# Hybrid decoder layer on 8 cores: inputs two pairs ahead, weights loaded ahead, last copy by columns, squares paired on GpSimd

## The diff under test

It has four parts. (1) `inputs` of a pair is issued two pairs ahead of `outputs`, and `earlier_inputs` of the next chunk one pair sooner. (2) Six of the ten weight blocks are loaded, and three copied to bf16, ahead of the last chunk's pairs; the other copies are spread as 3, 2, 1, 1 instead of 3, 3, 3, 1. (3) The last chunk's copy to bf16 is divided between ScalarE and VectorE by columns (1024 and 1032 of all 128 partitions) instead of by partitions (96 and 32), and ScalarE runs one small sigmoid at the phase's end. (4) GpSimd adds the squares of two steps, and TensorE sums each pair once; there are four square buffers instead of two, and the sum row is copied after the fourth instead of the second gate of the next group.

```diff
@@ pe, scan phase
             inputs(4 * k)
+            inputs(4 * k + 1)
             for q in range(4 * k, 4 * k + 4):
-                if q % 4 < 3:
-                    inputs(q + 1)
-                elif k < 3:
+                if q % 4 < 2:
+                    inputs(q + 2)
+                elif q % 4 == 2 and k < 3:
                     earlier_inputs(k + 1)
                 outputs(q)
@@ pe, GLU
-        def square_sum(k):
-            c, m = divmod(k, 4)
-            e.wait_ge(*at("gsq", k))
+        def square_sum(p):
+            c, m = divmod(p, 2)
+            e.wait_ge(*at("gsum", p))
             if m == 0 and c > 0:
                 e.wait_ge(*at("gms", c - 1))
-            e.matmul(ps[2][0:1, 0:8 * GC[c][1]], ones, sq2[k % 2][:, 0:8 * GC[c][1]], start=(m == 0), stop=(m == 3)).then_inc(*up("gss", k))
+            e.matmul(ps[2][0:1, 0:8 * GC[c][1]], ones, sq2[2 * p % 4][:, 0:8 * GC[c][1]], start=(m == 0), stop=(m == 1)).then_inc(*up("gss", p))
-        for k in range(22):
+        for k in range(24):
             if k < 20:
                 glu(k)
-            if k >= 2:
-                square_sum(k - 2)
+            if k >= 4 and k % 2 == 0:
+                square_sum(k // 2 - 2)
@@ act, scan phase
+            if i == 2:
+                e.wait_ge(*at("pre", (3, 7, 1)))
...
+        def half_by_tokens():
+            for i in range(4):
+                e.wait_ge(*at(f"y_in{i}", 12 + i))
+            e.activation(ybq[3][:, 0:1024].rearrange("p (j t) -> p j t", t=8), by_token(z3)[:, 0:128, :], AF.Copy).then_inc(*up("y_bf", "last"))
...
+            if k == 3:
+                for i in range(3):
+                    gate_weights(i)
             for q in range(4 * k, 4 * k + 4):
...
                 if q >= 12:
-                    for i in range(3 * (q - 12), min(10, 3 * (q - 12) + 3)):
+                    for i in ((3, 4, 5), (6, 7), (8,), (9,))[q - 12]:
                         gate_weights(i)
-        by_tokens(e, 3, 0, 96)
+        half_by_tokens()
+        e.activation(gs[0][:, 0:2], scalars, AF.Sigmoid).then_inc(*up("sig", "table"))
@@ act, GLU
-            if k >= 2:
-                e.wait_ge(*at("gss", k - 2))
-            e.activation(sq2[k % 2][:, 0:n], gs[k % 3][:, 0:n], AF.Square, scale=512.0 ** -0.5).then_inc(*up("gsq", k))
+            if k >= 4:
+                e.wait_ge(*at("gss", k // 2 - 2))
+            e.activation(sq2[k % 4][:, 0:n], gs[k % 3][:, 0:n], AF.Square, scale=512.0 ** -0.5).then_inc(*up("gsq", k))
@@ dve, end of the scan phase
-        by_tokens(e, 3, 96, 128)
+        for i in range(4):
+            e.wait_ge(*at(f"y_in{i}", 12 + i))
+        e.tensor_copy(ybq[3][:, 1024:8 * NJ].rearrange("p (j t) -> p j t", t=8), by_token(z3)[:, 128:NJ, :]).then_inc(*up("y_bf1", "last"))
@@ dve, GLU
-            e.wait_ge(*at("gss", 4 * c + 3))
+            e.wait_ge(*at("gss", 2 * c + 1))
...
-            if k % 4 == 1 and k > 4:
+            if k % 4 == 3 and k > 4:
                 sums(k // 4 - 1)
@@ pool, GLU
             e.tensor_copy(mixS[:, m, 8 * j0:8 * (j0 + nb)], gs[k % 3][:, 0:8 * nb]).then_inc(*up("mix_s", k))
+            if k % 2:
+                e.wait_ge(*at("gsq", k))
+                a, b = (sq2[(k - 1 + i) % 4][:, 0:8 * nb] for i in range(2))
+                e.tensor_tensor(a, a, b, ALU.add).then_inc(*up("gsum", k // 2))
@@ sp, scan phase
-        for i in range(3):
+        for i in range(6):
             gate_weights(i)
         for q in range(12, 16):
...
-            for i in range(3 * (q - 11), min(10, 3 * (q - 11) + 3)):
+            for i in ((6, 7, 8), (9,), (), ())[q - 12]:
                 gate_weights(i)
```

More of the change, by code:

```diff
@@ L49, in last @@
         return 1 if self.known is None else self.known.n[name]
-SEMS = """consts memo w_in0 w_in1 w_in2 w_in3 w_in4 w_in5 w_vec w_pool x_in0 x_in1 x_in2 sq ln rstd hn hn_tp hnT u_acc u_out
+SEMS = """sig gsum consts memo w_in0 w_in1 w_in2 w_in3 w_in4 w_in5 w_vec w_pool x_in0 x_in1 x_in2 sq ln rstd hn hn_tp hnT u_acc u_out
 z_tp z_act z_vec z_edge acc rope_in0 rope_in1 rope_a rope_b rope_add v_out v_tiles
@@ L66 @@
 PH_C = ("arg ang sin absv cos decay coef bu_pre pre swap state st_copy bu rot_v rot_sum scan rot y_acc y_out gelu "
-        "g_out y_in y_in0 y_in1 y_in2 y_in3 y_bf y_bf1 w_glu w_out").split()
-PH_D = ("glu gate gated gsq gss gms gcol gstd grs mix_s proj res res_sq res_std "
+        "g_out y_in y_in0 y_in1 y_in2 y_in3 y_bf y_bf1 w_glu w_out sig").split()
+PH_D = ("glu gate gated gsq gsum gss gms gcol gstd grs mix_s proj res res_sq res_std "
         "res_rstd res_hn res_tp hn2T hs_out0 hs_out1 hs_out2 hs_out3").split()
@@ L292, in build_program @@
     wglub = bf("wglub", 4 * 512).rearrange("p (c n) -> p c n", c=4)
-    sq2 = [f32("sq20", 416)]
+    sq2 = [f32(f"sq2{i}", 416) for i in range(2)]
     top[0] = R_T + 4096
     wstD.append(f32("wstD2", 1024))
-    sq2.append(f32("sq21", 416))
+    sq2 += [f32(f"sq2{i}", 416) for i in range(2, 4)]
+    assert top[0] <= R_T + 6144
     top[0] = R_K
@@ L890, in act @@
                 if k > 0 and q % 4 == 1:
-                    by_tokens(e, k - 1, 0, 128)
+                    by_tokens(e, k - 1)
                 if q >= 12:
-                    for i in range(3 * (q - 12), min(10, 3 * (q - 12) + 3)):
+                    for i in ((3, 4, 5), (6, 7), (8,), (9,))[q - 12]:
                         gate_weights(i)
-        by_tokens(e, 3, 0, 96)
+        half_by_tokens()
+        e.activation(gs[0][:, 0:2], scalars, AF.Sigmoid).then_inc(*up("sig", "table"))
         for s in PH_C:
@@ L1451, in pool, with by_tokens @@
             e.tensor_tensor(actT[:, fc, t0:t0 + n], accg[k % 3][:, 0:n], accv[k % 3][:, 0:n], ALU.mult).then_inc(*up("act_out", k))
[L1453 to L1464, removed]
+    def by_tokens(e, k):
+        e.wait_ge(*at("y_in", k))
+        e.activation(ybq[k].rearrange("p (j t) -> p j t", t=8), by_token(yrow[k]), AF.Copy).then_inc(*up("y_bf", k))
     def sp(e):
```

## The computation

```python
def s5_ssm(u, ...):                       # 32 groups of 16 channels, 64 complex states each
    bu = jnp.einsum('gpc,blgc->blgp', b_bar, u)
    _, states = lax.associative_scan(combine, (a, bu), axis=1)
    y = jnp.einsum('gcp,blgp->blgc', c_c, states).real + d_skip * u
    return y
...
        y = jax.nn.gelu(s5_ssm(u, ...))
        ssm = y * jax.nn.sigmoid(y @ w_glu[i] + b_glu[i])
        mix = jnp.concatenate([rms_norm(attn, g_attn[i]), rms_norm(ssm, g_ssm[i])], axis=-1)
        h = h + mix @ w_out[i]
        h = h + conv_ffn(rms_norm(h, ln2_g[i]), w_up[i], conv_w[i], conv_b[i], w_down[i])
```

## Baseline

| what | us |
|---|---|
| median of 3 executions | 1383.2 (1381.93 to 1462.84) |
| the profiled execution's own time | 1379.93 |
| its span, slowest core (6) | 1378.4 |
| spans of the 8 cores | 1365.7 to 1378.4 |
| granted TensorE clock, mean of each core | 0.873 to 0.882 |

### One profiled run, no edit

How to read it: one execution, slowest core, us unless ns; L and a number is a source line. 1 busy time by engine, 2 the same in 40 slices (tenths; PEclk the granted TensorE clock), 3 DMA queues, 4 the chain that set the end, 5 groups by cost and what they waited for, 6 DMA issues and landing times.

```text
span 1378.4 us, 20772 instructions; the slowest of 8 cores (1365.7 to 1378.4 us)
## 1 busy us (share of the span) xinstructions
PE 1013.6 (74%) x6004; PEld 504.4 (37%) x6004; DVE 911.0 (66%) x1425; ACT 658.4 (48%) x1317; POOL 327.4 (24%) x243
## 2 busy tenths in 40 slices
PE   1696678677778742332317896999999999969997
PEld 0353334334434431121101343554444444424443
DVE  2573366587988748878835596688888888833322
ACT  2784313356767844554155354555555555521111
POOL 1411333243330010000002000455545455410000
PEclk9998898888989985555558998899999999989999
DMA  5952211321111203213452164232222332123232
GB/s 161 313 177 87 77 47 33 92 74 33 48 46 63 68 26 49 51 11 61 107 166 65 57 239 180 92 123 106 93 92 92 113 117 92 62 77 122 92 123 92
DMA packets 47119, 131.65 MB, mean 96 GB/s; under 512 B 13832, under 2 KB 18568, under 8 KB 43792
## 3 DMA queue, kind: packets, MB, share of 16 engines
q1 hardware_dynamic: 47008, 130.32, 29.6%
HBM read 107.67 MB, written 20.99 MB: 93 GB/s over the span
## 4 chain that ended last, share of the span: by engine, by line
DVE 36%; PE 35%; issue 13%; DMA 6%; ACT 6%; SPq 2%; DVEq 1%; ACTq 0%; POOL 0%; POOLq 0%
PE psum L769 11%; DVE accg L1365 10%; DVE accv L1365 10%; PE psum L531 5%; PE psum L564 5%; DMA xt<-xw 4%; PE psum L727 3%; DVE mx L1038 2%; PE psum L759 2%; ACT hnb L781 1%; ACT hnT L795 1%; DMA gs<-Zp 1%; ACT pbf L802 1%; DVE xr L1338 1%; PE psum L518 1%
## 5 line engine op out<-in xcount | busy, mean ns | idle before, releaser
L759 PE MATMUL psum<-hn2T,wub 128*128 128x412 bf16 (+1 forms) x1760 | 336.8, 338 | 13.0 <-POOL wub L1435 9.6
L759 PEld LDWEIGHTS psum<-hn2T,wub 128*128 128x128 bf16 x1760 | 160.1, 97 | 189.5 <-issue 82.7
L1365 DVE SCALAR_TENSOR_TENSOR accg<-psum,cw_s,accg 128x410 f32<-128x410 f32 (+1 forms) x220 | 141.8, 645 | 46.5 <-DVE accv L1365 18.1
L531 PE MATMUL psum<-winu,hnT 128*128 128x512 bf16 x512 | 134.9, 411 | 41.1 <-ACT hnT L795 38.2
L769 PE MATMUL psum<-wdb,actT 128*128 128x512 bf16 x704 | 153.9, 382 | 12.8 <-POOL actT L1451 12.8
L1365 DVE SCALAR_TENSOR_TENSOR accv<-psum,cw_s,accv 128x410 f32<-128x410 f32 (+1 forms) x220 | 141.8, 645 | 32.1 <-DVE accg L1365 19.5
L1451 POOL TENSOR_TENSOR actT<-accg,accv 128x410 bf16<-128x410 f32 (+1 forms) x110 | 116.3, 1057 | 169.1 <-DVE accv L1365 161.7
L960 ACT ACTIVATE accg<-accg 128x410 f32<-128x410 f32 (+1 forms) x110 | 60.0, 545 | 146.8 <-DVE accg L1365 146.8
L781 ACT ACTIVATE hnb<-xt 128x1024 bf16<-128x1024 f32 x64 | 68.0, 1063 | 81.6 <-DMA xt<-xw 81.5
L769 PEld LDWEIGHTS psum<-wdb,actT 128*128 128x128 bf16 x704 | 69.2, 98 | 97.3 <-issue 15.6
L795 ACT ACTIVATE hnT<-psum 128x1024 bf16<-128x1024 bf16 x64 | 65.3, 1020 | 73.4 <-PE psum L518 72.9
(11 more groups left out here) (221 smaller groups left out, 1628.4 us busy)
## 6 DMA issues: line engine op xcount, KB each, us to landing
xt<-xw SPq DMA_DIRECT2D x64, 512.0 KB, 4.1
wus<-wup SPq DMA_DIRECT2D x22, 1024.0 KB, 6.6
wds<-wdown SPq DMA_DIRECT2D x22, 512.0 KB, 4.5
xr<-xo SPq DMA_DIRECT2D x16, 512.0 KB, 3.9
hs<-xr SPq DMA_DIRECT2D x16, 512.0 KB, 2.6
hr<-hs SPq DMA_DIRECT2D x16, 512.0 KB, 4.1
out<-ob SPq DMA_DIRECT2D x16, 512.0 KB, 2.9
wst<-win SPq DMA_DIRECT2D x15, 512.0 KB, 8.2
```

Source lines behind the costliest of these rows:

```text
L531: ins = e.matmul(ps[u_bank(t)], h[:, dc, t % 8, :], winu[:, dc, :], start=(dc == 0), stop=(dc == 7))
L759: ins = e.matmul(ps[(2 * k + gv) % 8][:, 0:n + 2], wub[fc % 2][:, dc, gv * 128:(gv + 1) * 128], hn2T[:, dc, t0:t0 + n + 2], start=(dc == 0 ...
L1365: e.scalar_tensor_tensor(a, ps[(2 * k + gv) % 8][:, 1 - i:n + 1 - i], cw3[:, ch, 1 - i:2 - i], a, ALU.mult, ALU.add).then_inc(*up("tap", ( ...
```

## Expected

Between about 530 and 774 us one chain of VectorE, a drain through DMA, then TensorE was taken to set the time. Savings of 14.3 + 8 + 1.8 + 4 = 28 us gave 1355 us, range 1345 to 1368.

## On the chip

New time over old: 0.9853, so faster.

| | before | after |
|---|---|---|
| median, us | 1382.6 (1381.39 to 1462.84, 4 executions) | 1362.8 (1359.9 to 1404.81, 4 executions) |
| ratio, 95% interval | | 0.9853 (0.9826 to 0.988) |
| spans of the 8 cores in the profiled execution | 1365.7 to 1378.4 | 1350.6 to 1360.0 |

What follows compares the result with a forecast made beforehand.

Steps and rivals of the forecast that it cites:

- the first part: Scan: input matmuls issued two pairs ahead close VectorE's waits of 2.24 and 1.45 us before rotations; 14.3 us with chunk ends.
- another outcome: Drain's DMA round trips stay slow and GpSimd's sums delay gates: about 18 us, 1365 us; within 2% was given 0.48.
- the chunk ends: Scan: a last pair's output matmuls stop queuing behind those of the earlier windows, about 1 us more.
- The drain step: Last y to GLU: weights loaded earlier free the last GELU, 8 of 12 us; halving the last copy, 1.8 us.
- the divided copy: Drain: the last copy, 3.66 us on 32 partitions, becomes two halves side by side, 1.8 us.
- The GLU step: GLU loop: half the square sums go, freeing 8 us; TensorE's wait for the later sum row leaves 4 us.
- the next bound: GLU loop: with half the square sums gone, ScalarE's sigmoid and square bound a step at about 1.2 us.

## Review

### Why the prediction was right in its direction and range, and too high by 8 us

The forecast of 28 us had three parts: 14.3 us from the scan, 9.8 from the drain behind it (last y to first GLU matmul) and 4 from the GLU loop. In stages, averaged over the eight cores, 17.0, 3.5 and -0.3 us came, and 1.3 us were lost in the column matmuls behind the loop. Only the first part held. That 1362.8 us lies well inside the range of 1345 to 1368 is in part luck: the scan gave more than forecast and covered some of what the other two missed. The prediction also named another outcome, 18 us and 1365 us, should the DMA round trips of the drain stay slow and GpSimd's sums hold up the loop; both did, and 20 us came.

**The main cause of the gain** is that the input matmuls of a pair go ahead of the output matmuls of earlier pairs. It took 17.0 us from the scan (132.6 to 119.6 us in three chunks, 39.3 to 35.4 in the last); alone it made the kernel 14.6 us faster, with a ratio of 0.9894 (0.9869 to 0.9919), against 20 us for the whole change. The step was right, the term too small. It added the two waits of VectorE in a chunk, 2.24 and 1.45 us, to 13.3 us, and gave about 1 us to the chunk ends together. The waits vanished as reckoned (the last chunk, which has no end of this kind, gained 3.9 us), but each of the first three ends gave about 1.1 us, since the last y no longer waits 1.11 to 1.42 us behind 24 matmuls of the earlier windows.

**The drain step failed: 9.8 us forecast, 3.5 measured.** The prediction took the last GELU, held behind weight copies, for what sets the end of the drain, and counted 8 of its 12 us of delay, and 1.8 for the divided copy. The GELU did come 9 us sooner after the last y. But SyncE's queue works on one pair at a time, a store, a wait for its landing, a load, and was nearly as late as the GELU even in the kernel before: there it was done with the third pair 0.1 us before the last GELU ended. With the GELU out of the way the queue sets the end, and weight loads beside the pairs stretch their stores. With the late loads left out, two stores fell from 7.1 and 4.9 us to 2.2 and 2.1, and the drain from 21.7 to 17.1 us. The last copy did shrink, from 3.66 to 2.1 us, but the sigmoid's table load of 1.28 us moved into the drain, to be gained back in the loop. With the inputs part alone the drain grew, from 25.1 to 26.7 us; so moving weight loads ahead and dividing the copy gave 5.0 us on top of that part.

**The GLU step had the wrong sign: 4 us saved forecast, 1.7 us lost.** It set 8 us of halved square sums against 4 us that TensorE waits for the sum row, copied two gates later, and took ScalarE for the next bound, at 1.2 us a step. In the steady loop almost nothing came: a group of four steps took 7.1 us before and 7.06 after, because in the changed kernel two limits stand at almost the same height. With the row copied early again a group took 6.70 us, held by GpSimd, whose two casts and one add for two steps fill its time; with the add left out and the row late, 6.51 us, held by the wait. Only with both gone did it take 4.7 to 5.2 us, about the 1.2 us a step of the prediction, and the loop fell from 40.4 to 29.3 us. What was lost was lost at the loop's end, for which the prediction had no term: with the pairing undone it took 34.2 us from the first to the last GLU matmul instead of 33.5, but 4.5 us instead of 6.9 from there to the first column matmul, since the last squares then wait for neither the late row copy nor GpSimd's add (this tail was 6.8 us with the row early, 6.0 without the add, 5.1 with neither).

The prediction priced the wait alone, and gave GpSimd no price. Beside VectorE its work is dearer than alone: the casts went from 558 to 1019 ns on average, and a gate product of 0.9 us took up to 1.7. In the timeline a cast that starts 0.79 us before a product ends takes 1.19 us and ends 0.40 us after it, where one alone takes 0.53: most of its work comes after the product. The Trainium skill, page "SBUF — State Buffer", section "Who interferes with whom", states that a VectorE instruction with two SBUF inputs contends with a GpSimd instruction that reads SBUF, and that the port pair which they share is an exclusive lock; the traces agree. The add is not what stretches the casts: with it left out they still took 0.78 to 0.98 us on average, and with the pairing undone 0.53 to 0.57. With halved square sums TensorE takes two GLU steps in a row, and a cast falls beside the next step's product; that this is the reason was not tested.

**A cost that the prediction did not see: TensorE's clock behind the loop.** TensorE was busy 5.9 of the last 12 us of the loop instead of 10.5 of 13.6, and the granted clock fell to 0.50 (1.2 GHz) for the 34 column matmuls that follow: 7.0 us instead of 3.8 on the cores compared, 6.7 instead of 5.5 on average over eight. With the pairing undone they took 4.6 us. Fewer square sums are not the cause by themselves. With the add left out and the row early TensorE had as few, but was busy 70 to 73% of the last 12 us ahead of the column matmuls, instead of 47 to 68% in the changed kernel, and they took 5.4 us (cores 0 to 3). With only the add left out it was busy 56 to 57% and they took anything from 3.9 to 7.1 us. So a loop full of waits goes with the lower clock more often than not here, but what decides it on a given core is open. The Trainium skill, page "TensorE: Matmul & The Clock Gate", section "HAM oscillation — how this bites in real kernels", describes a kernel whose waits for DMA between bursts of matmuls drop the array to its lower clock. The rows agree in kind, with waits for other engines in place of DMA, up to 3.12 us in the tail.

Together: 17.0 + 3.5 - 0.3 - 1.3 us, less 0.2 and 0.8 ahead and behind, which no part of the change explains, are the 17.8 us of the mean span, to within rounding. With the pairing undone and the other three parts kept the ratio to the kernel before was 0.9832 (0.9815 to 0.985), against 0.9853 for the whole change; the intervals overlap, and the stages say that pairing costs more than it gives.

### What to carry to other kernels

When work is put in order on one engine, look for what a later stage needs and put it ahead of what still has to wait: this moved no work and gave most of the gain, and all of its size could be read as idle time in front of one engine, the chunk ends included. Before counting a delay as gained, look in the trace for what stands just behind it (here a queue that takes one pair at a time) and which transfers run beside that. When a stage seems bound by one engine, price what its relief does to the others, and to the loop's last steps: two limits of nearly equal height hide each other, and removing one shows almost nothing.

### What the runs showed of the hardware

- GpSimd's cast of 128x408 float32 to bf16 takes 0.53 us alone and 1.19 us when VectorE multiplies two SBUF tensors meanwhile; its add of two such float32 tensors takes 1.04 us, and 1.84 in one group with such a product beside it.
- A pair's store of 257 KB to HBM takes 2.1 us with the queue to itself and 3.5 beside the loads of the pair ahead. On the core shown it takes 4.9 us beside one 512 KB weight load and such loads, and 7.1 beside three weight loads.
- The same 34 tiny matmuls take 3.8 us at full granted clock and 7.0 us at half of it, and behind loops that ended alike they took 3.7 to 6.5 us on the eight cores of the kernel before.
